# Seven block products in place of eight in the short convolution's input projection

### What is the reference?

```python
def short_conv_mixer(x, s_conv, w_in, w_dw, b_dw, w_out):
    gate_b, gate_c, h = jnp.split(x @ w_in, 3, axis=-1)
    conv, s_conv = causal_dwconv(gate_c * h, s_conv, w_dw, b_dw)
    return (gate_b * conv) @ w_out, s_conv
```

### What was edited?

The ten later units of this projection are computed by block sums (the Strassen-Winograd scheme). The output of a unit, 256 features x 520 tokens, is cut into 2x2 blocks of 128 features x 260 tokens, and the contraction over 1024 into two halves of 512. Eight products of such blocks become seven, each of 4 contraction steps x 3 matmuls of 260 columns. Three of the seven take sums of weight blocks and sums of token blocks, one more a sum of weight blocks alone, one more a sum of token blocks alone.

GpSimd makes the four weight sums of each unit (128x512 each, `weight_sums`) and two of the five adds that put the output together; VectorE makes the other three out of PSUM, and the four token sums once (`seven_first`). High and low parts are now made of the plain first half of the unit, of three sums, and of the second half (one block of which has been replaced by the fourth sum): 1024 + 1536 + 1024 columns in place of 2048. The joins of the two low sums fall away here. Copies of three partial results go from PSUM to SBUF on ScalarE. Renamed semaphores elsewhere have no other effect and are left out below, as are the removed loops (they stand above).

```diff
+        t_raw = slot("t_raw", 8, [P, 4, KD // 2, HQ])
+        t_lo = place("t_lo", [P, 4, KD // 2, HQ], F32R, H + 8 * B)
+        t_hi = place("t_hi", [P, 4, KD // 2, HQ], F32R, H + 30 * B)
+        S_AT = 4 * (KD // 2) * HQ * 4
+        s_raw = place("s_raw", [P, 2, 3, KD // 2, P], F32, H + 8 * B + S_AT)
+        s_lo = place("s_lo", [P, 2, 3, KD // 2, P], F32R, H + 8 * B + S_AT)
+        s_hi = place("s_hi", [P, 2, 3, KD // 2, P], F32R, H + 30 * B + S_AT)
...
+        p1_copy, p5_copy = ln_s1[:, 0:HQ], ln_s1[:, HQ:N]
+        p7_copy, p16_sum = ln_s2[:, 0:HQ], ln_s2[:, HQ:N]
...
+        JOIN_IN = [0, 2 * NF - 4]
+        SEVEN = 10
+        prod_done, part_lo, part_hi, w_sums = sem("prod_done"), sem("part_lo"), sem("part_hi"), sem("w_sums")
+        c_added, p_copied, c22_made = sem("c_added"), sem("p_copied"), sem("c22_made")
+        AT_P1, AT_P5, AT_P6, AT_P7, AT_C11, AT_P53, AT_P74 = range(1, 8)
+        P1_COPIED, P5_COPIED, P7_COPIED, C11_COPIED = range(1, 5)
+        P75_SUMMED, C22_SUMMED = 1, 2
+        def seven_bank(n, i):
+            o = (4 * (n % 2) + i) * 512
+            return ps_t[:, o:o + HQ]
+        def seven_unit(n):
+            return U_SCIN + 2 + n
+        def f_half(w, u, f):
+            return w(u, KD, 256)[:, :, f * P:(f + 1) * P]
+        def quarter(w, u, f, h):
+            return w(u, KD, 256)[:, 4 * h:4 * h + 4, f * P:(f + 1) * P]
...
-        used += [(tile_done, TD_SC + 2 * v + 2) for v in range(12)]
+        used += [(tile_done, TD_SC + 2 * v + 2) for v in range(2)] + [(prod_done, 7 * n + 7) for n in range(SEVEN)]
...
+            def product(out, wh, wl, xh, xl, again=False):
+                for k in range(KD // 2):
+                    e.matmul(out, wh[:, k], xh[:, k], start=(k == 0 and not again), stop=False, skip_group_check=True)
+                    e.matmul(out, wh[:, k], xl[:, k], start=False, stop=False, skip_group_check=True)
+                    mm = e.matmul(out, wl[:, k], xh[:, k], start=False, stop=(k == KD // 2 - 1), skip_group_check=True)
+                mm.then_inc(prod_done, 1)
+            def summed_product(n, bank_no, i, t):
+                if n == 0:
+                    e.wait_ge(sem("t_parts"), 4 + t + 1)
+                product(seven_bank(n, bank_no), s_hi[:, n % 2, i], s_lo[:, n % 2, i], t_hi[:, t], t_lo[:, t])
+            def plain_product(n, bank_no, f, h, xh, xl, again):
+                u = seven_unit(n)
+                product(seven_bank(n, bank_no), quarter(hi_of, u, f, h), quarter(lo_of, u, f, h), xh, xl, again)
+            for n in range(SEVEN):
+                e.wait_ge(part_lo, 2 * n + 1)
+                if n < 2:
+                    e.wait_ge(sc_free, 2 * n + 2)
+                else:
+                    e.wait_ge(p_copied, 4 * (n - 2) + C11_COPIED)
+                plain_product(n, 0, 0, 0, x_hi[:, 0:4, 0:HQ], x_lo[:, 0:4, 0:HQ], False)
+                e.wait_ge(part_lo, 2 * n + 2)
+                if n >= 2:
+                    e.wait_ge(c_added, 3 * (n - 2) + 3)
+                summed_product(n, 1, 0, 0)
+                summed_product(n, 2, 1, 1)
+                summed_product(n, 3, 2, 2)
+                e.wait_ge(p_copied, 4 * n + P1_COPIED)
+                plain_product(n, 0, 0, 1, x_hi[:, 4:8, 0:HQ], x_lo[:, 4:8, 0:HQ], True)
+                e.wait_ge(lo_made, seven_unit(n) + 1)
+                e.wait_ge(p_copied, 4 * n + P5_COPIED)
+                plain_product(n, 1, 1, 0, x_hi[:, 4:8, HQ:N], x_lo[:, 4:8, HQ:N], True)
+                e.wait_ge(p_copied, 4 * n + P7_COPIED)
+                if n == 0:
+                    e.wait_ge(sem("t_parts"), 8)
+                plain_product(n, 3, 1, 1, t_hi[:, 3], t_lo[:, 3], True)
...
+            def weight_sums(n):
+                u = seven_unit(n)
+                w = [[quarter(raw_of, u, f, h) for h in range(2)] for f in range(2)]
+                x = s_raw[:, n % 2]
+                e.wait_ge(raw_loaded[buffer_of[u]], 16 * turn_of[u])
+                if n >= 2:
+                    e.wait_ge(prod_done, 7 * (n - 2) + 7)
+                else:
+                    e.wait_ge(out_done, 32)
+                e.tensor_tensor(x[:, 0], w[1][0], w[1][1], ALU.add).then_inc(w_sums, 1)
+                e.wait_ge(w_sums, 4 * n + 1)
+                e.tensor_tensor(x[:, 1], x[:, 0], w[0][0], ALU.subtract).then_inc(w_sums, 1)
+                e.tensor_tensor(x[:, 2], w[0][0], w[1][0], ALU.subtract).then_inc(w_sums, 1)
+                e.wait_ge(w_sums, 4 * n + 3)
+                e.tensor_tensor(w[1][0], w[0][1], x[:, 1], ALU.subtract).then_inc(w_sums, 1)
+            def seven_sums():
+                weight_sums(0)
+                for n in range(SEVEN):
+                    j, part = (n + 2) // 3, (n + 2) % 3
+                    if n < SEVEN - 1:
+                        weight_sums(n + 1)
+                    e.wait_ge(p_copied, 4 * n + P5_COPIED)
+                    e.wait_ge(p_copied, 4 * n + P7_COPIED)
+                    e.tensor_tensor(p7_copy, p7_copy, p5_copy, ALU.add).then_inc(c22_made, 1)
+                    e.wait_ge(c22_made, 2 * n + P75_SUMMED)
+                    e.wait_ge(c_added, 3 * n + 1)
+                    if part == 1 and j:
+                        e.wait_ge(tile_free, TF_SC + 2 * j)
+                    elif j:
+                        e.wait_ge(sem("sc_gated"), 2 * j)
+                    e.tensor_tensor(tmp[:, 2 * part + 1, HQ:N], p16_sum, p7_copy, ALU.add).then_inc(c22_made, 1)
...
+                if n == 1:
+                    seven_sums()
...
+            def high_plain(n):
+                u = seven_unit(n)
+                e.wait_ge(raw_loaded[buffer_of[u]], 16 * turn_of[u])
+                e.activation(f_half(hi_of, u, 0), f_half(raw_of, u, 0), ACT.Copy).then_inc(part_hi, 1)
+            def high_sums(n):
+                u = seven_unit(n)
+                e.wait_ge(w_sums, 4 * n + 3)
+                e.activation(s_hi[:, n % 2], s_raw[:, n % 2], ACT.Copy).then_inc(part_hi, 1)
+                e.wait_ge(w_sums, 4 * n + 4)
+                e.activation(f_half(hi_of, u, 1), f_half(raw_of, u, 1), ACT.Copy).then_inc(hi_made, 1)
+            def seven_first():
+                high_plain(0)
+                for t in range(4):
+                    e.wait_ge(sem("t_parts"), t + 1)
+                    e.activation(t_hi[:, t], t_raw[:, t], ACT.Copy).then_inc(sem("t_hi_made"), 1)
+                high_sums(0)
+            def conv_start(j):
+                for f in range(2):
+                    e.wait_ge(tile_free, TF_SC + 2 * j + f + 1)
+                    e.activation(tmp[:, 6 + f, :], tmp[:, 4 + f, :], ACT.Identity,
+                                 bias=vec(V_LN, COL_SCB + 2 * j + f), scale=vec(V_LN, COL_SCW + 2 * KD + 2 * j + f))
+                    e.activation(last_rows[:, 2 * j + f, :], tmp[:, 4 + f, T - 2:N], ACT.Copy
+                                 ).then_inc(sem("ch_rows"), 1)
+            def gated_hi(j):
+                for f in range(2):
+                    e.wait_ge(sem("sc_gated"), 2 * j + f + 1)
+                    e.activation(h_hi[:, 2 * j + f, :], tmp[:, 6 + f, :], ACT.Copy).then_inc(sem("h_hi_made"), 1)
+            def short_conv():
+                for v in range(2):
+                    for f in range(2):
+                        e.wait_ge(tile_done, TD_SC + 2 * v + f + 1)
+                        e.activation(tmp[:, 2 * v + f, :], acc(2 * v + f), ACT.Copy).then_inc(sc_free, 1)
+                for n in range(SEVEN):
+                    j, part = (n + 2) // 3, (n + 2) % 3
+                    if part == 0:
+                        conv_start(j - 1)
+                    if n < SEVEN - 1:
+                        high_plain(n + 1)
+                    else:
+                        stage_hi(e, U_SCOUT)
+                    e.wait_ge(prod_done, 7 * n + AT_P1)
+                    if n:
+                        e.wait_ge(c_added, 3 * (n - 1) + 1)
+                    e.activation(p1_copy, seven_bank(n, 0), ACT.Copy).then_inc(p_copied, 1)
+                    e.wait_ge(prod_done, 7 * n + AT_P5)
+                    if n:
+                        e.wait_ge(c22_made, 2 * (n - 1) + C22_SUMMED)
+                    e.activation(p5_copy, seven_bank(n, 1), ACT.Copy).then_inc(p_copied, 1)
+                    if n < SEVEN - 1:
+                        high_sums(n + 1)
+                    e.wait_ge(prod_done, 7 * n + AT_P7)
+                    e.activation(p7_copy, seven_bank(n, 3), ACT.Copy).then_inc(p_copied, 1)
+                    if part == 0:
+                        gated_hi(j - 1)
+                    e.wait_ge(prod_done, 7 * n + AT_C11)
+                    if part == 1:
+                        e.wait_ge(tile_free, TF_SC + 2 * j)
+                    e.activation(tmp[:, 2 * part, 0:HQ], seven_bank(n, 0), ACT.Copy).then_inc(p_copied, 1)
+                stage_hi(e, U_SCOUT + 1)
+                conv_start(3)
+                gated_hi(3)
...
-                stage_hi(e, m + 2)
+                if n != 1:
```

(115 more changed lines are left out.)

### What did one profiled run look like?

One profiled execution on the slowest core, in us unless ns is written; L12 is line 12 of the kernel. 1 busy time (PEld: TensorE's weight loads), 2 busy tenths in 40 slices (PEclk: granted clock), 3 DMA queues, 4 the chain that ended last, 5 costly groups with the idle time before them and its releaser, 6 DMA issues.

```text
span 1255.7 us, 21650 instructions
## 1 busy us (share of the span) xinstructions
PE 1240.7 (99%) x9484; PEld 1167.7 (93%) x9484; DVE 752.1 (60%) x1198; ACT 510.2 (41%) x783; POOL 92.3 (7%) x104
## 2 busy tenths in 40 slices
PE   9999999999999999999999999999999999999996
PEld 8999998999999999999999999999999999999996
DVE  4878875577766666643356454477766666652235
ACT  5443235525545445432215434336544544542111
POOL 2000000016000000000005000005100000000001
PEclk9999999999999999999999999999999999999999
DMA  8332325312233223322312323312323322322421
GB/s 256 118 103 68 103 83 165 103 66 73 96 101 102 73 96 101 101 66 86 133 61 67 116 86 101 119 51 68 106 96 102 101 75 94 101 93 93 129 66 68
DMA packets 123821, 122.05 MB, mean 97 GB/s; under 512 B 4023, under 2 KB 121920, under 8 KB 123712
## 3 DMA queue, kind: packets, MB, share of 16 engines
q1 hardware_dynamic: 123168, 120.22, 29.6%
q0 software_dynamic: 144, 0.39, 0.1%
q10 hardware_dynamic: 416, 0.07, 0.0%
HBM read 114.51 MB, written 6.55 MB: 96 GB/s over the span
## 4 chain that ended last, share of the span: by engine, by line
PE 88%; DVE 2%; ACT 2%; DMA 1%; issue 0%
PE ps L427 23%; PE ps L423 14%; PE ps L425 14%; PE ps L424 14%; PE ps L428 11%; PE ps L450 4%; PE ps L454 2%; DMA w_raw<-in_w_sc_in 1%; ACT w_hi L405 0%; DVE tmp L2121 0%; DVE w_lo L412 0%; PE ps L915 0%; DVE tmp L2118 0%; ACT x L1434 0%; ACT x_parts L1432 0%; PE ps L886 0%
## 5 line engine op out<-in xcount | busy, mean ns | idle before, releaser
L423 PE MATMUL ps<-x_parts,w_hi 128*128 128x264 f32 (+1 forms) x1232 | 352.9, 286 | 0.0
L425 PE MATMUL ps<-x_parts,w_lo 128*128 128x264 f32 (+1 forms) x1232 | 349.2, 283 | 0.0
L424 PE MATMUL ps<-x_parts,w_hi 128*128 128x264 f32 (+1 forms) x1232 | 347.9, 282 | 0.0
L412 DVE TENSOR_TENSOR w_lo<-w_raw,w_hi 128x2048 fp32r<-128x2048 f32 (+1 forms) x98 | 223.7, 2283 | 115.5 <-ACT w_hi L405 115.0
L427 PE MATMUL ps<-x_parts,w_hi 128*128 128x512 f32 x800 | 284.0, 394 | 0.2
L405 ACT ACTIVATE w_hi<-w_raw 128x2048 fp32r<-128x2048 f32 (+1 forms) x98 | 184.1, 1879 | 154.8 <-DMA w_raw<-in_w_ffn_out 129.2
L423 PEld LDWEIGHTS ps<-x_parts,w_hi 128*128 128x128 f32 x1232 | 232.1, 188 | 10.3 <-issue 4.0
L424 PEld LDWEIGHTS ps<-x_parts,w_hi 128*128 128x128 f32 x1232 | 232.1, 188 | 0.1
L425 PEld LDWEIGHTS ps<-x_parts,w_lo 128*128 128x128 f32 x1232 | 231.9, 188 | 0.0
L428 PE MATMUL ps<-x_parts,w_lo 128*128 128x256 f32 x800 | 223.4, 279 | 0.0
L427 PEld LDWEIGHTS ps<-x_parts,w_hi 128*128 128x128 f32 x800 | 150.2, 188 | 30.8 <-DVE w_lo L412 0.6
(11 more groups left out here) (300 smaller groups left out, 1675.7 us busy)
## 6 DMA issues: line engine op xcount, KB each, us to landing
w_raw<-in_w_ffn_in SPq DMA_DIRECT2D x44, 1024.0 KB, 4.9
w_raw<-in_w_ffn_out SPq DMA_DIRECT2D x15, 1024.0 KB, 5.2
w_raw<-in_w_mix_in SPq DMA_DIRECT2D x13, 1024.0 KB, 5.2
w_raw<-in_w_sc_in SPq DMA_DIRECT2D x12, 1024.0 KB, 4.9
w_raw<-in_w_ffn_out SPq DMA_DIRECT2D x8, 768.0 KB, 4.3
w_raw<-in_w_mix_out SPq DMA_DIRECT2D x3, 1024.0 KB, 6.7
w_raw<-in_w_sc_out SPq DMA_DIRECT2D x3, 1024.0 KB, 4.9
x_tok<-in_x_prompt SPq DMA_DIRECT2D x4, 512.0 KB, 6.3
```

The lines of the kernel that those rows point to most:

```text
L412: e.tensor_tensor(lo_of(u, k, c), raw_of(u, k, c), hi_of(u, k, c).bitcast(F32), ALU.subtract).then_inc(lo_made, 1)
L423: e.matmul(out, wh, parts[:, 1, k, lo:hi], start=start, stop=False)
L424: e.matmul(out, wh, parts[:, 0, k, lo:hi], start=False, stop=False)
L425: mm = e.matmul(out, wl, parts[:, 1, k, lo:hi], start=False, stop=stop)
```

### What were the times without the change?

| what | value |
|---|---|
| time, median of 3 | 1256.61 us (1256.18 to 1256.76) |
| the profiled execution's own time | 1257.47 us |
| span of the profiled execution | 1255.7 us |
| TensorE matmul busy (PE) | 1240.7 us, 99% |
| weight load busy (PEld) | 1167.7 us, 93% |
| VectorE busy (DVE) | 752.1 us, 60% |
| ScalarE busy (ACT) | 510.2 us, 41% |
| GpSimd busy (POOL) | 92.3 us, 7% |
| share of the chain that ended last | PE 88%, DVE 2%, ACT 2%, DMA 1% |
| granted TensorE clock, mean | 0.998 |

### Faster or slower?

New time over old: 1.0176, so slower.

The changed kernel takes 1278.81 us (1277.99 to 1279.56, 4 executions) against 1256.68 us (1256.18 to 1257.02) for the kernel before: 22.1 us more, a ratio of 1.0176 with a 95% interval of 1.016 to 1.0192. The two profiled executions, which took 1277.99 and 1257.47 us, have spans of 1276.2 and 1255.7 us; they differ by 20.5 us, and it is this difference that the traces can divide.

A forecast was written before the change was run, and what follows sets the result against it. TensorE bounded the stretch before; afterwards GpSimd's and VectorE's added SBUF work would. Loop 6 to 18 us, head 11 to 17 and end 2 summed to about 28 us more: 1284 us, range 1262 to 1304.

The forecast's parts named there:

- The gain of TensorE: Ten units: fewer columns, seven eighths, so TensorE always fed needs 9.9 us a unit instead of 11.3, 14 us less.
- the two engines shut each other out: SBUF operands: GpSimd and VectorE work adds up; side by side, subtractions took 2.68 for 0.82 and 2.71 for 2.29 us.
- the sign: Whole kernel: slower or faster than before; predicted slower, chance 0.84, against faster 0.12 and within 0.2% 0.04.
- The head: Before the ten units: token and weight sums start only when x is complete, about 692 us; TensorE stalls 11 to 17 us.
- The loss inside the ten units: Loop: GpSimd's 7.4 plus VectorE's work make 13.7 us a unit against 11.3 before; some 6 to 18 us more.
- the mis-sized term: Loop, per unit: GpSimd's four 512-column weight sums at 1.47 us each, part of its 7.4 us.
- The end: After the last group's last product: both its tiles are gated only then, costing 2 us.
- The rival: Head, loop and end: engines interleave with little loss; TensorE gains 14, pays 6 and 2 us; 1250.6 us; chance of faster 0.12.

### Why was the prediction right: the token and weight sums, made in turns, cost more than the eighth product saves?

The main cause of the 22.1 us is that GpSimd and VectorE exclude each other while both work on operands in SBUF, so that the weight sums and VectorE's own work add up instead of running side by side. The ten units come to 119.3 us in the changed kernel against 114.0 before, and TensorE waits 14.2 us ahead of the first of them, at the head. Three changes of the new kernel show the cause. When GpSimd's weight sums were cut to 8 columns from the third unit on, the ten units took 103.1 us instead of 119.3 and the kernel 1261.3 us; when four subtractions of 512 columns whose results nobody reads were put behind the narrow sums, the ten units took 115.8 us and the kernel 1274.5 us. So 12.7 of the 16.2 us came back; VectorE's low parts of the sums had a median of 2.59 us where it had been 1.75, and no other engine was listed as waiting for GpSimd. And when the second unit's sums were merely started later, after the low parts of the token sums, those low parts fell from 8.97 to 4.68 us, TensorE's wait from 14.2 to 9.9 us, and the kernel from 1278.8 to 1274.7 us. The other 3.5 of the 16.2 us are open: in part the products simply wait for the sums, for VectorE stood idle twice, 5.3 us in all, until the last weight sum of a unit was there.

- **The gain of TensorE, 14 us in ten units, was forecast about rightly.** The new matmuls follow each other at 0.12 us, and a unit has 84 of them, 10.1 us; ten units, always fed, would take 101 us against the 114.0 measured before, 13 us less. With the sums cut to 8 columns, 103.1 us were reached; the 2 us above that are the slower matmuls behind the wait at the head, 24 that followed each other at 0.216 us (an estimate: 24 times 0.096 us, 2.3 us).
- **That the two engines shut each other out, read from a single pair of operations in the trace of before, was the step that decided the sign, and it holds.** In the changed kernel VectorE's operations of 1040 columns with two SBUF inputs took 2.2 to 2.3 us beside GpSimd's sums, and the low parts among them 1.17 us with GpSimd silent. The Trainium skill, "SBUF — State Buffer", section "Who interferes with whom", says that a VectorE instruction with two SBUF inputs contends with a GpSimd instruction that reads SBUF and that the contention is an exclusive lock, while one with at most one SBUF input, outside the modes that use two ports, does not contend. The trace agrees on both counts: the first are the 2.2 to 2.3 us above, and VectorE's adds with one input in PSUM took 0.41 to 0.43 us throughout, also at 741.28 and 741.62 us, inside a GpSimd sum that ran from 740.88 to 742.51 us.
- **The head, a stall of 11 to 17 us forecast because token sums and weight sums wait for the complete x, came out at 13.6 us.** That is how much later the first of the ten units starts, 709.73 against 696.1 us. Eight token operations at 1.17 and a low part at 1.2 us, begun at 690.7 us, would on VectorE alone have ended at 701.2, 5 us after 696.1 (an estimate from those rows); the eight GpSimd sums taking turns with them make up the other 8.5 us. Starting four of the eight later took 4.3 us off the wait.
- **The loss inside the ten units, 6 to 18 us forecast, was 5.3 us, just under that range.** The forecast added both engines' SBUF times, 13.7 us a unit. As far as the rows tell, the mis-sized term is the price of a GpSimd sum of 512 columns, put at 1.47 us after another subtraction of that width. At the head, taking turns with VectorE's 1040 columns, the sums followed each other every 2.23 us (from 691.91 to 705.30 us, six steps); with 1.17 for VectorE that leaves 1.06 us. With this price a unit's load is 4 x 1.06 + 2 x 0.76 + 4.0 + 2.3 = 12.1 us, three units 36.2 us; measured, three units of the loop took 36.8 us (727.29 to 764.07 us). TensorE needs 30.2 us for them and the kernel before took 34. That the two agree so closely is partly luck: in that stretch VectorE was idle for some 5 us, waiting for TensorE and for a weight sum, and GpSimd's two adds were recorded at 1.2 to 2.1 us, with what they were held up, and not at 0.76.
- **The end, 2 us forecast, cost 1.6 us.** Both tiles of the last group are gated after the last product; the output projection's next weight unit gets its low part 1.6 us later, relative to the projection's start, than before, and TensorE waits 1.45 us for VectorE there.
- **The rival, that the two engines interleave with little loss and the time falls to 1250.6 us, did not occur.** It asked for a head of 6 us, and the head cost 13.6. Even with the weight sums all but removed from the third unit on, that outweighed the 10.9 us that the ten units then gained (103.1 against 114.0): 1261.3 us.

In sum: 13.6 + 5.3 + 1.6 = 20.5 us, the difference of the spans, where 28 us was forecast. Of the 7.5 us between, 6.7 lie in the ten units (12 in the forecast's sum); the range of the whole, 1262 to 1304 us, was wide enough for that.

### What carries over to other kernels?

Trading matrix work for sums of operands pays only if an engine is free to make the sums, and an idle busy share of GpSimd is no such room when VectorE has many operations with two inputs in SBUF: add the two engines' SBUF times for one turn of the loop and compare that sum, not the longer of the two, with TensorE's time. In three units of this loop that sum was 36.2 us, by prices read from its own trace, against 30.2 us for TensorE, and 36.8 were measured; the forecast's prices, from the trace of before, had made it 41.1. One loop shows this, and part of its time is plain waiting for the sums. Where both engines must work, keep GpSimd out of the stretches in which somebody waits for VectorE: one added wait gave back 4.1 of the 22.1 us.

### What was not expected?

TensorE's clock, and that its loss was free. After the 14.2 us wait at the head the granted clock was at its lower level (1.2 of 2.4 GHz; 0.54 from 709 to 713 us), and the first twelve matmuls followed at 0.216 us instead of 0.12. The same was seen twice more inside the loop, behind waits of 2.15 us that ended at 764.07 and 800.79 us. But in the kernel in which the second unit's sums were started later, waits of the same 2.15 us, which ended at 760.14 and 796.90 us, were followed by matmuls at full speed. One stretch of each, first the changed kernel (granted clock in the column after the five engines, whose busy us and instruction counts stand before it):

```profile
760.00:770.00 10.00, 7.85 (x52) 7.54 (x51) 9.86 (x12) 7.66 (x14) 6.65 (x5) 0.83 0.06 21
```

```profile
760.00:770.00 10.00, 7.70 (x59) 7.28 (x60) 9.90 (x10) 5.74 (x10) 6.67 (x5) 1.00 0.32 105
```

Slow matmuls until 767.3 us look like a loss of some 1.4 us (3.2 us times 1 - 0.12/0.216). The next wait of TensorE shows that it wasn't one. In the changed kernel:

```profile
764.07 0.58 PE L1179 MATMUL ps<-x_parts,w_hi 128*128 128x260 f32 x1 [2.15 <-ACT ln_s L1606]
770.29 0.39 PE L1179 MATMUL ps<-x_parts,w_hi 128*128 128x260 f32 x1 [0.18 <-DVE w_lo L2170]
```

and with the second unit's sums started later:

```profile
760.14 0.39 PE L1179 MATMUL ps<-x_parts,w_hi 128*128 128x260 f32 x1 [2.15 <-ACT ln_s L1608]
766.38 0.39 PE L1179 MATMUL ps<-x_parts,w_hi 128*128 128x260 f32 x1 [1.66 <-DVE w_lo L2172]
```

The next unit starts 6.2 us later in both, since VectorE's low part sets it; at full speed TensorE only waits 1.5 us longer for it. Three units take 36.7 us with the slow matmuls (764.07 to 800.79) and 36.8 us without (760.14 to 796.90). So inside this loop the lower clock cost nothing, because TensorE was not what set the time; at the head it can have cost at most 1.2 us (2.76 us until 712.49 us, reckoned in the same way). Where TensorE did set the time, with the weight sums cut to 8 columns, the slow matmuls behind the head were the 2 us that the ten units took above 101. Why a wait of 2.15 us was followed by the lower clock in one kernel and not in the other, none of the runs was made to explain.
